# Per-row scaling of the second attention layer's q and z weights: on GpSimd instead of VectorE

**Profile.** One profiled execution on the slowest core, in us unless ns is written; L12 is line 12 of the kernel. 1 busy time (PEld: TensorE's weight loads), 2 busy tenths in 40 slices (PEclk: granted clock), 3 DMA queues, 4 the chain that ended last, 5 costly groups with the idle time before them and its releaser, 6 DMA issues.

```text
span 2456.5 us, 40589 instructions; the slowest of 8 cores (2438.7 to 2456.8 us)
## 1 busy us (share of the span) xinstructions
PE 2318.6 (94%) x13328; PEld 1097.4 (45%) x13572; DVE 1583.7 (64%) x3349; ACT 1132.8 (46%) x1526; POOL 56.4 (2%) x92
## 2 busy tenths in 40 slices
PE   4899999999999899999999999799999999999996
PEld 2454444444444544444444444344444444444444
DVE  4748567656643576686678665366666566777767
ACT  3334224323424343234224324566666556777764
POOL 0100000000001000000000000000000000000001
PEclk8999999999999999999999999899999999999998
DMA  9956427532233545445434324334434554333442
GB/s 203 211 150 138 128 62 154 138 106 67 69 114 112 174 95 129 145 112 137 134 115 138 120 106 163 127 123 125 123 123 139 163 177 158 125 125 125 143 154 87
DMA packets 122411, 321.69 MB, mean 131 GB/s; under 512 B 76192, under 2 KB 78240, under 8 KB 99232
## 3 DMA queue, kind: packets, MB, share of 16 engines
q1 hardware_dynamic: 113104, 249.35, 31.3%
q0 software_dynamic: 9104, 69.74, 14.9%
HBM read 276.32 MB, written 95.68 MB: 151 GB/s over the span
## 4 chain that ended last, share of the span: by engine, by line
PE 72%; DVE 10%; DMA 9%; issue 5%; ACT 3%; SPq 1%; DVEq 0%; ACTq 0%; POOLq 0%
PE pb L72 44%; PE pq L72 24%; DMA stg<-adaT 4%; PE ps L72 3%; DVE sS L99 2%; PE pv L72 2%; DMA wz<-adaT 2%; DVE P L93 2%; DVE xsq L93 1%; DMA xs_d<-xb 1%; ACT P L78 1%; DVE hb L102 1%; SPq L81 1%; DVE stg L102 1%; DMA ots<-otm 1%
## 5 line engine op out<-in xcount | busy, mean ns | idle before, releaser
L72 PE MATMUL pb<-hb,wu 128*128 128x512 bf16 (+2 forms) x2263 | 479.0, 366 | 26.7 <-DVE hb L102 11.1
L72 PE MATMUL pb<-hb,wz 128*128 128x512 bf16 (+2 forms) x2259 | 467.1, 362 | 3.3 <-ACT zb L78 0.9
L72 PE MATMUL pb<-mb,wo 128*128 128x512 bf16 (+1 forms) x2134 | 452.8, 371 | 2.4
L78 ACT ACTIVATE zb<-pb,bias_sb 128x512 bf16<-128x512 f32 (+2 forms) x288 | 177.2, 652 | 572.3 <-PE pb L72 495.9
L72 PEld LDWEIGHTS pb<-hb,wu 128*128 128x128 bf16 x2304 | 221.3, 99 | 275.0 <-issue 38.0
L72 PEld LDWEIGHTS pb<-hb,wz 128*128 128x128 bf16 x2304 | 217.2, 98 | 243.3 <-issue 1.8
L78 ACT ACTIVATE ub<-pb,asw 128x512 f32<-128x512 f32 (+2 forms) x288 | 187.2, 654 | 296.3 <-PE pb L72 261.4
L72 PEld LDWEIGHTS pb<-mb,wo 128*128 128x128 bf16 x2176 | 209.2, 99 | 242.2 <-issue 2.4
L78 ACT ACTIVATE P<-ps 128x1024 bf16<-128x1024 f32 x256 | 247.7, 1022 | 99.9 <-PE ps L72 99.7
L99 DVE TENSOR_TENSOR_SCAN sS<-ub,cs 128x512 f32<-128x512 f32 x192 | 246.2, 1282 | 15.1 <-ACT ub L78 11.8
L102 DVE SCALAR_TENSOR_TENSOR xb<-pb,mods,xb 128x512 f32<-128x512 f32 (+2 forms) x144 | 100.9, 706 | 234.2 <-PE pb L72 234.1
(11 more groups left out here) (133 smaller groups left out, 1845.3 us busy)
## 6 DMA issues: line engine op xcount, KB each, us to landing
xb<-xs_d SPq DMA_DIRECT2D x70, 1024.0 KB, 7.2
stg<-adaT SPq DMA_DIRECT2D x96, 512.0 KB, 4.3
xs_d<-xb SPq DMA_DIRECT2D x43, 1024.0 KB, 4.8
xb<-xf SPq DMA_DIRECT2D x16, 1024.0 KB, 7.8
stg<-xs_d SPq DMA_DIRECT2D x10, 1024.0 KB, 8.0
y<-xb SPq DMA_DIRECT2D x9, 1024.0 KB, 4.9
wz<-adaT SPq DMA_DIRECT2D x16, 512.0 KB, 18.8
xs_d<-stg SPq DMA_DIRECT2D x5, 1024.0 KB, 5.6
```

The costliest lines, as they stand in the source:

```text
L72: return Issued(self, self.eng and self.eng.matmul(*a, **k))
L78: return Issued(self, self.eng and self.eng.activation(*a, **k))
```

**Old kernel.**

- time, median of 3 runs: 2456.71 us
- the profiled execution: time; span of the core shown: 2458.53 us; 2456.8 us (core 4)
- spans of the eight cores: 2438.7 to 2456.8 us
- granted TensorE clock, mean of a core: 0.982 to 0.986
- busy: PE, DVE, ACT, POOL: 94%, 64%, 46%, 2%
- the two scalings of layer 3 on VectorE, 8 instructions each: 3.25 us each, starting at 1973.00 and 1999.85 us
- TensorE idle in item 7 before P*V matmuls, released by `P<-P,E` on VectorE: 0.46, 1.36 and 1.78 us
- VectorE `m<-m,ots`, 128x512 bf16, in items 5 to 7: 0.41 to 0.43 us
- VectorE `P<-P,E`, 128x1024 bf16, mean: 684 ns

**Computes.**

```python
h = modulate(rmsnorm(x, norm_g[l]), shift, scale)     # rmsnorm(x) * g * (1 + scale) + shift
q, z = jnp.split(h @ w_in, 2, axis=-1)                # attention layer
...                                                   # banded attention, window 128, 16 heads, sinks
x = x + gate[:, None, :] * ((o * jax.nn.silu(z)) @ w_out)
```

**Patch.** The two calls that scale layer 3's weights leave VectorE's program and are put into GpSimd's, behind its load of `wz2`. They issue the same eight `tensor_scalar` instructions on the same data, with the same waits (for the factors, and for the bias matmuls that read the unscaled weights). GpSimd's next load, `wo2` of layer 3, now comes behind them. Layer 2's scalings stay on VectorE.

```diff
@@ vector_b
                 if n > 0:
                     dve_bres(dve, n - 1, 1)
-                if n == 7:
-                    dve_scale(dve, 3, 0)
                 for u in range(8):
...
                     if u == 4 and n == 7:
                         dve_bbias(dve, 3, 1)
-                        dve_scale(dve, 3, 1)
...
@@ gpsimd_b
             load(wq2, "bq", 1, "d_bq")
             pool.wait_ge("p_bz", (7, 7))
             load(wz2, "bz", 1, "d_bz")
+            dve_scale(pool, 3, 0)
+            dve_scale(pool, 3, 1)
             pool.wait_ge("p_bo", (7, 7))
             load(wo2, "bo", 1, "d_bo")
```

**Effect.** The edit cost 0.9% of the run time.

With the two scalings on GpSimd the kernel takes 2481.55 us (median), against 2456.71 us before. That is 24.8 us more. The ratio is 1.009, with a 95% interval of 1.0051 to 1.013, which is 12 to 32 us.

A forecast was written before the change was run, and what follows sets the result against it. TensorE was taken to bound item 7. 2456.7 + 9.5 (q wait) + 18 (z wait) + 6 (clock) - 3.5 (idle given back) made about 2486 us, range 2462 to 2502.

The forecast's parts named there:

- The path: Item 7 to 8, TensorE: GpSimd's 24 us per scaling overruns the room by 5.5 us for q, 13 us for z.
- The price of an instruction: GpSimd, layer 3's scalings: cost by columns, 1.56 us for 512, so about 3.0 us for 1024 and 24 us for eight.
- The room: TensorE, shift matmuls' end to first matmul with scaled weights: 18.5 us for q, 11 us for z.
- The sharing between the engines: GpSimd's scalings alternate with VectorE's two-SBUF-input products: 4 us added to q's scaling, 5 us to z's.
- The clock: TensorE behind the two waits: granted clock falls to 0.50, costing about 3 us each, 6 us together.
- What is given back: TensorE in item 7: idle of 0.46, 1.36 and 1.78 us behind VectorE's scalings goes, at most about 3.5 us.
- The slow side of the forecast: Alternation stretches each GpSimd instruction to 4.5 us, eight to 36 us; waits 17.5 and 25 us, time about 2508 us.
- The rival: Follow-up theory, item 7: GpSimd's SBUF use delays VectorE's products; loss follows GpSimd's work, half giving about 70 us; no chance given.

**Why the prediction was right in its result, and which step was too large.**

The main cause: TensorE stands still twice in item 7, the last 512 tokens of layer 2, for 6.4 us and for 15.6 us, until GpSimd has scaled layer 3's q and z weights. Behind each wait its clock is at half for some us. The number that shows it is the length of one stage on TensorE, from the 64 one-column matmuls that multiply the shift into the q weights (below: the shift matmuls; the scaling may start behind them) to the first output projection of item 8. It is 58.4 us before and 82.2 us after. It is 55.6 us when nobody scales layer 3's weights and GpSimd runs the same sixteen instructions on other data, for which TensorE does not wait. The forecast was 2486 us, within a range of 2462 to 2502; the kernel takes 2481.55 us.

Point by point:

- **The path.** The prediction said that TensorE has 18.5 us of room for the q scaling and 11 us for the z scaling, and that GpSimd would need 24 us for each. The waits show it, and the parts moved one at a time confirm it: the q weights alone cost 8.1 us and the z weights alone 16.2 us, though GpSimd's work is the same for both. What differs is the room.
- **The price of an instruction.** It was scaled by columns from a GpSimd instruction over 512 f32 columns of 1.56 us to 3.0 us for 1024 bf16 columns. Measured: 2.84 us. That is 2.77 ns a column against 3.05 ns of f32, so the bf16 type made it little cheaper, if at all. VectorE does the same instruction in 0.41 us, counted as an eighth of 3.25 us. The Trainium skill, page "GPSIMD Engine Reference", section "Engine selection", calls one-input operations on GpSimd "roughly line-rate". The measurement does not bear that out: 2.84 us is seven times VectorE's 0.41. At VectorE's pace, 3.25 us for eight, both scalings would have fitted their room.
- **The room.** For z it was taken from the trace before, 11 us, and came out at 9.4 us on core 7, from the end of the shift matmuls on the z weights at 2004.9 to the end of the P*V matmuls in front of the z matmuls at 2014.3. The idle that the change removes, 1.36 us and 0.24 of the 1.78 us, lay inside this room. For q it was 17.8 us instead of 18.5.
- **The sharing between the engines: the step that was mis-sized.** 4 and 5 us were added to the scalings, on the idea that VectorE's products with two SBUF inputs alternate with GpSimd's instructions. The eight instructions took 23.75 and 24.68 us, against 8 x 2.84 = 22.7 undisturbed: 1.0 and 2.0 us. What TensorE sees of sharing without any wait is 0.65 us (55.60 against 54.95 with GpSimd idle). Of the six pairs of attention products that VectorE ran during the two scalings on core 7, five took their usual 1.28 us and one took 1.94 us. The evidence for the 9 us was one short product that had taken 1.49 us instead of 0.41, and it was multiplied by the number of meetings. It had met a GpSimd product with two inputs; GpSimd's scaling has one. Whether that matters is not shown.
- **The clock.** 3 us for each wait was taken from an earlier idle of 3.3 us. Behind the first wait, the q and P*V matmuls up to the next scores took 6.64 us on core 7 instead of 4.05, and 1.4 to 2.6 us more over the eight cores. Behind the second wait the z matmuls took 1.3 to 2.9 us more (13.56 to 15.14 us instead of 12.25, where the trace has all 56 of them). Together a core lost 3.7 to 5.2 us, not 6. The longer wait did not cost more clock than the shorter one.
- **What is given back.** Forecast: at most about 3.5 us, TensorE's idle behind the two scalings of VectorE. With layer 3's scaling left out and GpSimd idle, 54.95 us are left of 58.41: 3.46 us. The agreement is partly luck. Only 2.90 of the 3.60 us of idle in the trace went away there, as 0.70 us stayed before one group of P*V matmuls; each idle that goes gives back more than its bracket says. In the changed kernel 1.54 us stayed.

The errors partly cancelled. Both scalings were priced 1.3 us too high and stretched 3 us too much, but the rooms were taken 0.7 and 1.6 us too long, and 0.8 us between the engines at the start and the end of the scalings was left out. So the waits came to 22.0 us instead of 27.5. The slow side of the forecast, each instruction stretched to 4.5 us, does not add up: waits of 17.5 and 25 us with the same 6 us of clock and 3.5 us given back make 2502 us, not 2508. The forecast itself is not touched by that.

The sum with measured terms, core by core: 22.0 (waits, with what the stretching of GpSimd's instructions adds to them) + 0.65 + 3.7 to 5.2 (clock) - 3.46 = 22.9 to 24.4 us. The stage got longer by 23.3 to 24.8 us; of the 0.4 us that is missing on each core, 0.2 is the idle of 1.54 us, which is 1.35 us in the kernel with GpSimd on other data. The rest is not accounted for.

The rival, that GpSimd's work slows VectorE and so TensorE, is not the cause here, but it is not nothing either. Where VectorE kept its own scaling and GpSimd worked beside it on other data, VectorE's eight scalings took 5.88 us instead of 3.25, and TensorE lost 7.2 us though it waited for nothing from GpSimd; on core 7, about 2 of its 6.7 us were matmuls at half clock behind the longer of two idle times. With each scaling split evenly between the engines, TensorE waited only 2.0 us for GpSimd but lost 4.7 us, 2.2 to 2.9 of it to the clock. A split at another point than half, or TensorE waiting for each row block by itself, was not tried.

**What to carry to other kernels.**

Work that is moved to a slower engine is judged by its latency between the event that lets it start and the consumer that needs it, not by how idle the new engine is: find these two points in the bottleneck engine's timeline and compare the distance with count x duration. An existing idle inside that distance must not be counted twice, once as given back and once as room. To tell a wait from contention, let the engine do the same instructions on other data with nobody waiting, and take the old engine's share away too, or its own contention is measured with it.

**What the runs showed of the hardware beyond this.**

- A GpSimd instruction and a VectorE product with two SBUF inputs did not exclude each other for their whole length. Where GpSimd ran the scaling's instructions on other data, a pair of VectorE products that began 0.93 us after a GpSimd instruction of 2.84 us ran in 1.32 us beside it (1.28 alone); one that began 0.43 us after took 1.82 us. A GpSimd instruction that began inside such a pair took 3.38 us. This case's traces show delays where one started near the other's start, up to about 1 us behind it. The Trainium skill, page "SBUF — State Buffer", section "SBUF: two separate sides", describes an exclusive lock for the whole instruction, where the other "fully blocks". These rows differ from that, and the measurement decides. An estimate of what full exclusion would have cost: four pairs of 1.28 us fell into the q scaling, about 5 us; it was stretched by 1.0 us.
- VectorE's one-input bf16 scaling (0.48 us an instruction in the trace, 3.25 us for eight) suffered more from GpSimd than its two-input products: 5.88 and 5.70 us for eight.
- TensorE's clock fell to 0.50 in an idle of 6.4 us and in one of 15.6 us. In the kernel with the scalings split it also fell after idle times of 1.30, 0.63 and 1.8 us with matmuls between them, on one core before and on another during the wait of 2.0 us that follows, and this cost 2.2 to 2.9 us. The long ones cost 1.3 to 2.9 us each. Idle times of 1.36 and 1.78 us in the same places in the kernel before did not bring it down.
